# Adding part of the expert rows on VectorE instead of TensorE in a decoder step

**Profiler page.** The page is one execution under the profiler, slowest core; times in us unless marked ns, Lnnn a source line. Parts: engine busy times, 40 slices in busy tenths (PEclk is TensorE's granted clock), DMA queues, the critical chain, the costliest instruction groups (busy, mean ns, idle before and its releaser), DMA issues.

```text
span 2257.8 us, 22478 instructions
## 1 busy us (share of the span) xinstructions
PE 1956.3 (87%) x7001; PEld 998.0 (44%) x7001; DVE 1194.8 (53%) x3225; ACT 1040.9 (46%) x3332; POOL 624.9 (28%) x560
## 2 busy tenths in 40 slices
PE   7999998589899679988799999887999969998765
PEld 3443565445345244443446545444343434454321
DVE  1121031297565867656445776565545544555693
ACT  2000222265565356556456565564545634544344
POOL 0000000043333322333333422333255422332222
PEclk9999788899999889999989999999999988998888
DMA  5142716199999889999999988999989989998775
GB/s 187 38 112 64 253 47 238 61 381 360 402 413 369 310 320 347 368 408 410 338 378 397 352 330 338 408 410 368 314 325 371 369 321 364 386 388 329 313 254 201
DMA packets 133968, 696.59 MB, mean 309 GB/s; under 512 B 22728, under 2 KB 32296, under 8 KB 65656
## 3 DMA queue, kind: packets, MB, share of 16 engines
q0 software_dynamic: 78016, 562.07, 64.1%
q1 hardware_dynamic: 55832, 133.07, 16.6%
HBM read 683.84 MB, written 15.44 MB: 310 GB/s over the span
## 4 chain that ended last, share of the span: by engine, by line
PE 62%; DMA 19%; DVE 9%; ACT 5%; issue 3%; POOL 1%; SPq 0%; ACTq 0%; POOLq 0%; DVEq 0%
PE bank L1478 24%; DMA arena<-in_peer_uv,expert 15%; PE bank L904 10%; PE bank L1178 4%; DVE arena L2404 3%; PE bank L1098 3%; PE bank L1287 2%; PE bank L1115 2%; PE bank L968 2%; PE bank L1163 2%; DMA arena<-in_cache_win_k 2%; PE bank L1214 1%; PE bank L1281 1%; PE bank L987 1%; PE bank L969 1%
## 5 line engine op out<-in xcount | busy, mean ns | idle before, releaser
L1478 PE MATMUL bank<-arena 128*128 128x512 f32 (+1 forms) x2080 | 1043.4, 634 | 154.3 <-ACT arena L1858 149.5
L856 POOL DMA_INDIRECT arena<-in_peer_uv,expert x512 | 575.3, 1124 | 1580.4 <-PE bank L1478 1089.8
L2404 DVE CUSTOM_DVE_ANT_0 arena<-arena 128x1024 f32<-128x1024 f32 x520 | 636.0, 1224 | 553.6 <-DMA arena<-in_peer_uv,expert 537.1
L1478 PEld LDWEIGHTS bank<-arena 128*128 128x128 f32 (+1 forms) x2080 | 381.5, 199 | 582.0 <-issue 364.4
L1848 ACT ACTIVATE arena<-arena 128x1 f32<-128x1 f32 x520 | 104.3, 200 | 656.6 <-DVE arena L2404 655.3
L1858 ACT ACTIVATE arena<-arena 128x128 f32<-128x128 f32 (+1 forms) x520 | 208.8, 402 | 52.1 <-PE bank L1478 2.9
L904 PE MATMUL bank<-arena 128*128 128x512 f32 (+3 forms) x560 | 227.5, 565 | 0.0
L1853 ACT ACTIVATE arena<-arena 128x1 f32<-128x1 f32 x520 | 201.3, 387 | 17.3
L1851 ACT ACTIVATE arena<-arena 128x1 f32<-128x1 f32 x520 | 193.9, 373 | 0.2
L904 PEld LDWEIGHTS bank<-arena 128*128 128x128 f32 (+1 forms) x560 | 93.6, 169 | 133.0 <-issue 127.9
L1849 ACT ACTIVATE arena<-arena 128x1 f32<-128x1 f32 x520 | 145.4, 280 | 0.0
(11 more groups left out here) (274 smaller groups left out, 1903.5 us busy)
## 6 DMA issues: line engine op xcount, KB each, us to landing
arena<-in_w_out SPq DMA_DIRECT2D x10, 2048.0 KB, 14.4
arena<-in_peer_wq SPq DMA_DIRECT2D x10, 2048.0 KB, 15.9
arena<-in_w_in SPq DMA_DIRECT2D x6, 2048.0 KB, 8.5
arena<-in_w_mq SPq DMA_DIRECT2D x5, 2048.0 KB, 20.4
arena<-in_w_mo SPq DMA_DIRECT2D x5, 2048.0 KB, 19.2
arena<-in_peer_uv,expert POOLq DMA_INDIRECT x512, 9.1
sc_proj<-arena SPq DMA_DIRECT2D x3, 1676.0 KB, 5.4
arena<-sc_proj SPq DMA_DIRECT2D x3, 1676.0 KB, 11.3
```

The source lines that it names most:

```text
L856: pool.indirect_dma_start(out=ring[:, p % RING, :], out_offset=None, in_=a["peer_uv"], in_offset=bass.IndirectOffsetOnAxis(ap=idx, axis=0) ...
L1478: ins = pe.matmul(banks[6 + half][0:R, :], diag[:, p % NDIAG, 0:R], ring[:, k, D + half * 512:D + (half + 1) * 512], start=(s == 0), stop= ...
L2404: dve.tensor_tensor_reduce(out=ring[:, k, 0:D], in0=ring[:, k, 0:D], in1=x, scale=GELU_B, scalar=0.0, op0=ALU.mult, op1=ALU.add, accum_out ...
```

**Old kernel.**

- time, median of 3 runs: 2253.91 us (2239.01 to 2259.62)
- the profiled execution: 2259.62 us
- its span in the profile: 2257.8 us
- TensorE, matmul busy: 1956.3 us (87%)
- VectorE busy: 1194.8 us (53%)
- ScalarE busy: 1040.9 us (46%)
- GpSimd busy: 624.9 us (28%)
- moved by DMA: 696.59 MB, mean 309 GB/s
- granted TensorE clock, mean: 0.927

**Task.**

```python
u_rows, v_rows = u[expert], v[expert]          # 128 rows of 1024 for each token
act = gelu(einsum('cd,chkd->chk', xc, u_rows))
return einsum('chk,chkd->cd', g * act, v_rows)  # added to h
```

**Patch.** 176 of the 512 prompt slots leave TensorE: in the first three tiles slots 1, 4 and 6 of every eight, in the last tile slots 2 and 6. For these, ScalarE makes no diagonal; VectorE multiplies the v half of the ring buffer by the coefficient and adds it to `h` in SBUF, with one scalar_tensor_tensor of 128x1024, three steps after the slot's dot product. VectorE then gives the ring buffer back. It waits for its own previous such operation and for the coefficient. Diagonals are counted over the slots that stay on TensorE. The closing sum of a tile waits for the last slot of both engines.

```diff
-PE_LAG = 2
+PE_LAG, V_LAG = 2, 3
...
+def on_vector(p):
+    t, s = divmod(p, SLOTS)
+    return t < PT and s % 8 in ((1, 4, 6) if t < PT - 1 else (2, 6))
...
+PE_ORDER = [p for p in range(TOTAL) if not on_vector(p)]
+DIAG_OF = {p: i for i, p in enumerate(PE_ORDER)}
+V_ORDER = [p for p in range(TOTAL) if on_vector(p)]
...
 # TensorE
             for p in range(NSLOT):
-                if p >= PE_LAG:
+                if p >= PE_LAG and not on_vector(p - PE_LAG):
                     expert_row(p - PE_LAG)
                 advance(keys, p)
                 advance(steps, p)
...
 # ScalarE, expert_weight
                 act.activation(cf, th, ACT.Identity, scale=gx, bias=gx).then_inc(coef_ready, 1)
-                if p >= NDIAG:
-                    act.wait_ge(row_free[(p - NDIAG) % RING], turn_of(p - NDIAG))
-                act.wait_ge(coef_ready, p + 1)
...
+                if not on_vector(p):
+                    n = DIAG_OF[p]
+                    if n >= NDIAG:
+                        before = PE_ORDER[n - NDIAG]
+                        act.wait_ge(row_free[before % RING], turn_of(before))
+                    act.wait_ge(coef_ready, p + 1)
+                    src = ident if t < PT else eye8[:, s, :]
+                    act.activation(diag[:, n % NDIAG, 0:P if t < PT else DB], src, ACT.Copy, scale=cf
+                                   ).then_inc(diag_ready, 1)
...
 # VectorE
+            def expert_row(p):
+                t = p // SLOTS
+                k, c = p % RING, p % NCOL
+                hv = h[:, hslot(t), :]
+                n = V_ORDER.index(p)
+                if n:
+                    before = V_ORDER[n - 1]
+                    dve.wait_ge(row_free[before % RING], turn_of(before))
+                dve.wait_ge(coef_ready, p + 1)
+                stt(out=hv, in0=ring[:, k, D:2 * D], scalar=cf_col[:, c:c + 1], in1=hv, op0=ALU.mult, op1=ALU.add
+                    ).then_inc(row_free[k], 1)
...
             for p in range(NSLOT):
                 expert_dot(p)
+                if p >= V_LAG and on_vector(p - V_LAG):
+                    expert_row(p - V_LAG)
...
                 advance(heads_left, p)
                 advance(steps, p)
```

More of the change, by code:

```diff
@@ L64, in turn_of @@
     return p // RING + 1
+def on_vector(p):
[4 more added lines that the diff above has]
+V_ORDER = [p for p in range(TOTAL) if on_vector(p)]
+LAST_PE = {t: max(p for p in PE_ORDER if p // SLOTS == t) for t in range(PT)}
+LAST_V = {t: max(p for p in V_ORDER if p // SLOTS == t) for t in range(PT)}
+FIRST_PE = {t: min(p for p in PE_ORDER if p // SLOTS == t) for t in range(NT)}
 FRONT_AT = {0: 0, 1: 0, 2: 108, 3: 242}
@@ L1469, in expert_row @@
                 t, s = divmod(p, SLOTS)
-                k = p % RING
+                k, n = p % RING, DIAG_OF[p]
                 R = P if t < PT else DB
-                if s == 0:
+                if p == FIRST_PE[t]:
                     for half in range(2):
                         claim(6 + half)
-                last = SLOTS * (t + 1) - 1 if t < PT else TOTAL - 1
-                pe.wait_ge(diag_ready, p + 1)
+                last = LAST_PE[t] if t < PT else TOTAL - 1
+                pe.wait_ge(diag_ready, n + 1)
                 for half in range(2):
-                    ins = pe.matmul(banks[6 + half][0:R, :], diag[:, p % NDIAG, 0:R],
+                    ins = pe.matmul(banks[6 + half][0:R, :], diag[:, n % NDIAG, 0:R],
                                     ring[:, k, D + half * 512:D + (half + 1) * 512],
-                                    start=(s == 0), stop=(p == last))
+                                    start=(p == FIRST_PE[t]), stop=(p == last))
                 ins.then_inc(row_free[k], 1)
@@ L1492, in _ @@
             for p in range(NSLOT - PE_LAG, NSLOT):
-                expert_row(p)
+                if not on_vector(p):
+                    expert_row(p)
             bank = claim(0)
@@ L1853, in expert_weight @@
                 act.activation(cf, th, ACT.Identity, scale=gx, bias=gx).then_inc(coef_ready, 1)
-                if p >= NDIAG:
-                    act.wait_ge(row_free[(p - NDIAG) % RING], turn_of(p - NDIAG))
-                act.wait_ge(coef_ready, p + 1)
-                src = ident if t < PT else eye8[:, s, :]
-                act.activation(diag[:, p % NDIAG, 0:P if t < PT else DB], src, ACT.Copy, scale=cf).then_inc(diag_ready, 1)
+                if not on_vector(p):
+                    n = DIAG_OF[p]
[6 more added lines that the diff above has]
+                                   ).then_inc(diag_ready, 1)
             def final_square(t):
@@ L2405, in expert_dot @@
                                          op0=ALU.mult, op1=ALU.add, accum_out=x_col[:, c:c + 1]).then_inc(dot_done, 1)
+            def expert_row(p):
[9 more added lines that the diff above has]
+                    ).then_inc(row_free[k], 1)
             def add_sum(t):
                 R = rows_of(t)
-                last = SLOTS * (t + 1) - 1 if t < PT else TOTAL - 1
+                last = LAST_PE[t] if t < PT else TOTAL - 1
                 dve.wait_ge(row_free[last % RING], turn_of(last))
+                if t < PT:
+                    dve.wait_ge(row_free[LAST_V[t] % RING], turn_of(LAST_V[t]))
                 for half in range(2):
@@ L2435, in _ @@
             dve.tensor_copy(expert_s[:, :], banks[0][:, 0:DB]).then_inc(routed, 1)
+            for p in range(NSLOT - V_LAG, NSLOT):
+                if on_vector(p):
+                    expert_row(p)
             for p in range(NSLOT, TOTAL):
```

**After the run.** Run time went up by 4.8%.

The changed kernel took 2361.81 us (median of 4 runs, 2345.57 to 2369.19), the kernel before 2256.76 us in the same series: ratio 1.0483, 95% interval 1.0393 to 1.0575. It is slower by about 5%. Every ratio here compares fast runs alone (one of the four runs before, 2279.30 us, was slow), so it is not quite the quotient of the medians beside it. The profiled execution took 2349.1 us; its span is 2347.3 us.

A forecast was written before the change was run, and what follows sets the result against it. The prediction took TensorE and the DMA engines to bound the kernel in turn. Off 2254 us it took 184 us for products leaving TensorE, less 65 us given back, net about 120 us: 2134 us, range 2030 to 2235 us.

The forecast's parts named there:

- 184 us off the chain of work: On the chain, the expert product's about 540 us was to shrink by 176/520, about 184 us.
- 65 us for the gather, VectorE and its waits: Estimated part of the 184 us given back to the gather, VectorE and its waits.
- the way in which the kernel could become slower: In the ring, VectorE's release three slots later leaves two to three of six gathers in flight; about 2314 us, slower chance 0.12.
- 0.34 us on the 176 moved slots: In the ring, a row every 3.64 us against 3.3, charged to each of the 176 slots only.
- 3.64 us a row: In the gather, the row interval expected with 2.5 gathers in flight at 9.1 us to land.
- 2.5 gathers in flight: In the ring, the assumed number of gathers under way, from two to three of six.
- 353 us off TensorE: On TensorE, work lost as 176 slots leave at 2.0 us a slot, about 353 us.
- 120 us: Over the whole kernel, the net gain forecast, about 120 us off 2254.
- 1287 ns: On VectorE, the price of each of the 176 added operations, about 227 us in all.
- room for most of it: On VectorE, 553.6 us of waiting ahead of dot products was to take in most of about 227 us of added work.
- The bound by stretches: Between the slots, TensorE was to bound 1200 to 1400 us and the DMA engines the next 200 us.
- 354 GB/s to 385: In the TensorE-bound stretches, the DMA rate could rise from 354 to 385 GB/s, shortening them by 8%.

**Why the prediction was wrong.**

**The main cause.** For 176 slots VectorE gives the ring buffer back only behind the dot product of the slot three later, and so only after that later row has landed, with its own new operation of 1.28 us still to run. The gather six slots after the held one waits for it, and those behind it wait too: 166 gathers waited 911.5 us in all for VectorE's new operation. It is shown from three sides. With the operation moved to one slot behind its dot product and nothing else changed, the kernel took 0.9854 of the time before, instead of 1.0483. With all products left on TensorE, but the late release and the added operation laid on the kernel before, it took 1.0579; the late release alone made that 1.0235, the operation alone 1.0110. And the changed kernel with a memset of one column in place of the operation, its buffers given back as late, took 1.0011. So the loss of 4.8% needs both: the release that waits for a later row, and the work that stands in it.

**Why three slots hurt and two hardly do.** In the changed kernel a landing is followed 2.7 us later by the issue of the gather that it sets free: 1.23 us of dot product, 1.28 us of the new operation, the rest the hand-over. In the stretch around 1110 us eight slots took 27.54 us, of which 18.57 us were two landings one after the other and 5.42 us two such turns. Part of such a landing is the transfer's own time on busy DMA engines, so this does not give the loss by itself; over the whole gather stage the DMA rate fell from 358 to 340 GB/s. The loss was largest where the ring had been quickest: the first of the four tiles, at 3.20 us a slot before, lost 47.7 us, and the third, at 3.43 us, lost 2.2 us. The turn would explain why late release and added work are worse together: the 1.28 us stand inside it, twice in eight slots, at most 0.32 us a slot; with the late release in place the operation added 0.10 us a slot (3.59 to 3.69) with all products on TensorE, and 0.17 us (3.44 to 3.61) without the 176. With the operation two slots behind its dot product, by the same walk through the order of the releases, 16 slots have three landings in sequence instead of four, and with one slot also three; the kernel took 0.9934 and 0.9854 of the time before. This arithmetic is an estimate, and that these counts set the time is argued, not shown; what the runs show is that the loss is there with three slots and gone with two.

**The step that failed: the sum left out when a buffer comes free.** The prediction took 184 us off the chain of work, for the products that leave TensorE, and put 65 us for the gather, VectorE and its waits on the other side. The late release of the buffers had no term in that sum. It stood as the way in which the kernel could become slower, with a chance of 0.12 and 2314 us. The mechanism there was the right one, but it was priced as 0.34 us on the 176 moved slots, 60 us. Gathers are issued in order, so a late buffer holds up the slots behind it too, and the stage grew by 86.5 us even though TensorE had been relieved. The same figures, put on all slots, would have told the sign: 3.64 us a row against the 3.45 us that a slot took in the mean before (the 3.3 us was that of one quick stretch) is 97 us over 512 slots, an estimate made afterwards. The changed kernel took 3.61 us a slot; that this is so near is partly luck, as the 2.5 gathers in flight behind the 3.64 us were a guess.

**What leaves TensorE: right in count, wrong in worth.** 176 products of 2.0 us were to take 353 us off TensorE. Its busy time fell by 157.2 us: the expert product by 229.8 us (1043.4 to 813.6), while its other work grew by 72.6 us (912.9 to 985.5), at a granted clock of 0.840 instead of 0.927. And what was taken off was worth less than 184 us. With buffers held for three slots and a memset in place of the new operation, taking the products off TensorE was worth 2.2%: 1.0235 times the time before with all of them there, 1.0011 without the 176. In the kernel that adds the row one slot late, where the gather waits only 125.4 us for VectorE, the gain net of the added operations is 1.5%, some 33 us. Even there the gather waits 872.0 us for TensorE's products, which take 780.3 us for 344 slots, 2.27 us each instead of 2.0. So 120 us would not have come off even where the late release hardly holds anything up; how much of the missing worth is the clock, and how much the transfers, no run separates.

**VectorE's idle time: the price was right, the conclusion was not.** The operation was put at 1287 ns and took 1280. But the 553.6 us of waiting ahead of the dot products was read as room for most of it. With the operations added and buffers given back on time, that wait fell to 413.4 us, and the operations cost 1.1%. With the late release VectorE was waiting for rows that it had itself delayed, and after the change it still waited 503.4 us.

**The bound by stretches: right for the kernel before, not for the gain.** The prediction said that TensorE bounds one stretch and the transfers the next; after the change the transfers bound more of the chain (28% for the gather against 15%). But it reckoned that freed TensorE time could raise 354 GB/s to 385. The stretch fell to 334, as a gather that has no buffer to land in was not issued.

**A port as a rival.** Adding the operations alone lengthened GpSimd's gather instruction from 1124 to 1216 ns in the mean, 47 us over 512, while the late release alone left it at 1111 ns. In all five kernels with the operations the mean was 1147 to 1216 ns, in the three without them 1109 to 1124 ns; so the operations go with a longer issue of gathers. The Trainium skill (SBUF — State Buffer, section "SBUF: two separate sides") warns that VectorE in its two-port modes locks GpSimd out of writing descriptors, so that a DMA seems blocked by a VectorE operation. No run here separates that lock from other causes of the longer instruction. In the changed kernel the gather's mean is 1147 ns, 23 ns over that of before, 12 us in all; and with the operation moved to one slot behind its dot product the mean is 1170 ns in a kernel that is faster than before. So the loss is not that.

**What to carry to other kernels.**

When work moves to another engine, ask when that engine gives the buffer back, and what must have arrived before it does. A release that waits for a later arrival in the same ring closes a loop: at worst one landing and its processing for every (ring depth minus lag) transfers, here three; as only some slots were held, it was two for every eight. Compare that with the time per transfer before counting the engine time that is saved. And idle time of an engine that waits for transfers is room only for work that doesn't delay the next transfer: the same operations cost 1.1% here with buffers given back on time, and were part of a loss of 4.8% with buffers given back late.

**What the runs showed of the hardware.**

Taking work from TensorE also lowered its clock: with 34% of the expert products gone the granted clock went from 0.927 to 0.840 in the mean; with all products left on TensorE and the same late release and operations it was 0.917. TensorE's part of the timeline of the changed kernel shows both levels (start, us, instructions, idle time before and what ended it):

```profile
1103.67 3.78 PE L1490 MATMUL bank<-arena 128*128 128x512 f32 x4 [5.09 <-ACT arena L1874]
1109.96 3.78 PE L1490 MATMUL bank<-arena 128*128 128x512 f32 x4 [2.50 <-ACT arena L1874]
1113.60 1.95 PE L893 MATMUL bank<-arena 128*128 128x128 f32 x8
1116.35 1.99 PE L1490 MATMUL bank<-arena 128*128 128x512 f32 x4 [0.81 <-ACT arena L1874]
```

The same four matmuls of a slot took 3.78 us after the engine had been idle for 5.09 and for 2.50 us, and 1.99 us after 0.81 us idle with eight transposes run just before. The granted clock in these stretches is 0.50, 0.50 and 1.00 of full speed: the levels of 1.2 and 2.4 GHz. The Trainium skill (TensorE: Matmul & The Clock Gate, "What's actually happening") says that the slow level is the default and that activity releases it; the trace agrees, at 3.78 against 1.99 us. Here the low clock eats part of what is taken off TensorE: a slot's product took 2.37 us in the mean (813.6 us for 344 slots) instead of 2.0. But it is not what made the kernel slower: with the operation one slot behind its dot product the clock is 0.852 to 0.871, and the kernel is faster than before at 0.927.
